# Second mixer: the input's low parts made in pairs behind four weight tiles, and the first exponential of the level loop made two gate copies sooner

**Profiler page.** One profiled execution on the slowest core, in us unless ns is written; L12 is line 12 of the kernel. 1 busy time (PEld: TensorE's weight loads), 2 busy tenths in 40 slices (PEclk: granted clock), 3 DMA queues, 4 the chain that ended last, 5 costly groups with the idle time before them and its releaser, 6 DMA issues.

```text
span 3265.5 us, 43785 instructions
## 1 busy us (share of the span) xinstructions
PE 3145.5 (96%) x15408; PEld 2521.3 (77%) x15408; DVE 1464.4 (45%) x2578; ACT 749.7 (23%) x1536; POOL 1906.6 (58%) x881
## 2 busy tenths in 40 slices
PE   7899999989999999998999999999999899999997
PEld 6688888868888877875588888887887558888886
DVE  3654530356542132876425444113287642544412
ACT  4411000432010123435601110012243550111001
POOL 4267777427777876001178777777600128877774
PEclk9999999999999999998999999999999899999998
DMA  3123223203322322111033332332211102232331
GB/s 120 46 86 97 96 97 97 68 30 105 97 96 97 100 82 91 46 46 52 14 97 97 99 96 96 97 98 78 84 46 48 51 20 96 92 105 96 96 97 71
DMA packets 71592, 263.16 MB, mean 81 GB/s; under 512 B 8064, under 2 KB 8064, under 8 KB 71296
## 3 DMA queue, kind: packets, MB, share of 16 engines
q1 hardware_dynamic: 71280, 259.53, 24.8%
q10 hardware_dynamic: 144, 1.45, 0.1%
HBM read 258.85 MB, written 2.10 MB: 80 GB/s over the span
## 4 chain that ended last, share of the span: by engine, by line
PE 56%; issue 21%; POOL 17%; DVE 4%; ACT 1%; POOLq 1%; DMA 0%; DVEq 0%; SPq 0%; ACTq 0%
PE bank L612 56%; POOL w_hi L1334 10%; POOL w_lo L1340 6%; DVE rope L1848 1%; DVE arena L1851 0%; DVE rope L1851 0%; DVE arena L2207 0%; DVE arena L1848 0%; PE bank L892 0%; DVE w_lo L2233 0%; ACT act_hi L1463 0%; DVE h_lo L1875 0%; POOL act_hi L1334 0%; DVE bank L1851 0%; DMA ring<-wstream 0%
## 5 line engine op out<-in xcount | busy, mean ns | idle before, releaser
L1334 POOL TENSOR_TENSOR w_hi<-ring,one 128x1024 fp32r<-128x1024 f32 x430 | 826.3, 1922 | 1279.2 <-PE bank L612 1224.1
L1340 POOL TENSOR_TENSOR w_lo<-ring,w_hi 128x1024 fp32r<-128x1024 f32 x422 | 1035.8, 2455 | 33.1
L612 PE MATMUL bank<-h_hi,w_hi 128*128 128x512 f32 x2256 | 895.8, 397 | 10.0 <-POOL w_lo L1340 5.3
L612 PE MATMUL bank<-h_hi,w_lo 128*128 128x512 f32 x2256 | 881.9, 391 | 0.0
L612 PE MATMUL bank<-h_lo,w_hi 128*128 128x512 f32 x2256 | 881.1, 391 | 0.0
L612 PE MATMUL bank<-act_hi,w_hi 128*128 128x512 f32 (+1 forms) x1392 | 516.1, 399 | 11.0 <-DVE act_lo L2085 9.2
L612 PEld LDWEIGHTS bank<-h_hi,w_hi 128*128 128x128 f32 x2256 | 424.4, 188 | 103.3 <-issue 9.4
L612 PEld LDWEIGHTS bank<-h_hi,w_lo 128*128 128x128 f32 x2256 | 424.1, 188 | 91.1
L612 PEld LDWEIGHTS bank<-h_lo,w_hi 128*128 128x128 f32 x2256 | 424.7, 188 | 85.7 <-issue 1.0
L612 PE MATMUL bank<-act_hi,w_lo 128*128 (+1 forms) x1120 | 441.8, 394 | 0.0
L612 PE MATMUL bank<-act_lo,w_hi 128*128 (+1 forms) x1104 | 416.4, 391 | 1.4 <-DVE act_lo L2414 1.4
(11 more groups left out here) (241 smaller groups left out, 3065.3 us busy)
## 6 DMA issues: line engine op xcount, KB each, us to landing
ring<-wstream SPq DMA_DIRECT2D x480, 512.0 KB, 3.5
par<-params SPq DMA_DIRECT2D x5, 656.5 KB, 4.8
x<-xT SPq DMA_DIRECT2D x4, 512.0 KB, 7.4
outT<-h SPq DMA_DIRECT2D x4, 512.0 KB, 2.7
cst<-const ACTq DMA_DIRECT2D x1, 1412.0 KB, 9.1
arena<-pos SPq DMA_DIRECT2D x1, 256.0 KB, 2.5
cst<-const SPq DMA_DIRECT2D x1, 24.5 KB, 2.4
```

What stands on the lines that cost most here:

```text
L612: return pe.matmul(out, lhsT, rhs, start=start, stop=stop)
L1334: return po.tensor_tensor(out, a, one.broadcast_to([P, n]), ALU.mult)
L1340: po.tensor_tensor(pair_[1], raw, pair_[0].bitcast(F32), ALU.subtract).then_inc(done.sem, 1)
```

**Timings so far.**

| | before |
|---|---|
| median of 3 runs | 3272.97 us (3264.53 to 3281.77) |
| the profiled execution | 3267.32 us, its span 3265.5 us |
| TensorE matmul busy | 3145.5 us, 96% |
| VectorE busy | 1464.4 us, 45% |
| ScalarE busy | 749.7 us, 23% |
| GpSimd busy | 1906.6 us, 58% |
| granted TensorE clock, mean | 0.982 |
| high part of a weight tile, L1334, mean | 1922 ns |
| low part of a weight tile, L1340, mean | 2455 ns |

**Computes.**

```python
h = rmsnorm(x, norm1_g[l])
(hq, hf, hi, hog, gq, gk, gv, glr, gog, nq_, nkc, nvc, ..., ngate, mgate) = split_cols(h @ w_in)
log_f = jnp.logaddexp(jnp.log(lbh), jnp.log1p(-lbh) + jax.nn.log_sigmoid(heads(hf, HG_HEADS)))
o_hg = chunked_gated_linear_attention(jax.nn.silu(heads(hq, HG_HEADS)), -jnp.expm1(log_f),
                                      heads(hi, HG_HEADS), log_f)
y_hg = head_rmsnorm(o_hg, hg_norm_g, h.dtype) * jax.nn.silu(hog)
y_gla = head_rmsnorm(o_gla, gla_norm_g, h.dtype) * jax.nn.silu(gog)
```

**Patch.** VectorE makes the eight low parts in four pairs; each pair first waits for one more product of the projection (the 4th to the 7th). ScalarE's exponential of the loop's very first level (u = 0, v = 1) is made right behind the copy of the gate block `("gog", 1)`, ahead of the copies of `("gog", 2)` and `("gog", 3)`, instead of at the loop's start. All other exponentials stay where they were.

```diff
--- before.py
+++ after.py
@@ -1664,8 +1664,21 @@
                     sc.wait_ge(*gl_s(l, i + 3))
                     sc.activation(m2["gk"][:, i, :], m2["gk"][:, i, :], ACT.Ln, bias=1.0).then_inc(gl_s.sem, 1)
 
+                def prefix_exp(u, v):
+                    m = (1 << v) >> 1
+                    c9, lf = 9 * u + v, LIN[u][3]
+                    if v == 1:
+                        sc.wait_ge(*(hf_l(l, u + 1) if u < 4 else gl_f(l, u - 3)))
+                    else:
+                        sc.wait_ge(*ln_p(l, 8 * u + v - 1))
+                    if c9 > 2:
+                        sc.wait_ge(*ln_q(l, c9 - 2))
+                    sc.activation(compact(m2["Eq"][c9 % 2], m), halves(lf, m, 1), ACT.Exp).then_inc(ln_e.sem, 1)
+
                 for key in YKEYS[17:BEFORE]:
                     copy_out(key)
+                    if key == ("gog", 1):
+                        prefix_exp(0, 1)
 
                 def out_copy(hd):
                     if hd >= 2:
@@ -1687,13 +1700,8 @@
                                 sc.wait_ge(*ln_k(l, c8 - 2))
                             sc.activation(compact(m2["Ek"][c8 % 2], m), halves(m2["X"], m, 0), ACT.Exp)\
                                 .then_inc(ln_f.sem, 1)
-                        if v == 1:
-                            sc.wait_ge(*(hf_l(l, u + 1) if u < 4 else gl_f(l, u - 3)))
-                        else:
-                            sc.wait_ge(*ln_p(l, c8))
-                        if c9 > 2:
-                            sc.wait_ge(*ln_q(l, c9 - 2))
-                        sc.activation(compact(m2["Eq"][c9 % 2], m), halves(lf, m, 1), ACT.Exp).then_inc(ln_e.sem, 1)
+                        if c9 > 1:
+                            prefix_exp(u, v)
                         if u > 0 and v in (1, 2):
                             high(2 * u - 1, v - 1)
                         if u > 0 and v == 3:
@@ -2159,6 +2167,8 @@
                     ve.scalar_tensor_tensor(low_part[:, j, :], x[:, j, :], par[:, PAR2["g_in"]][:, j:j + 1],
                                             bank[7][:, :], ALU.mult, ALU.mult).then_inc(hn.sem, 1)
                 for j in range(ND):
+                    if j % 2 == 0:
+                        ve.wait_ge(*y_mm(l, 4 + j // 2))
                     ve.wait_ge(*hh_t(l, j + 1))
                     ve.tensor_tensor(h_lo[:, j, :], low_part[:, j, :], h_hi[:, j, :].bitcast(F32), ALU.subtract)\
                         .then_inc(hh_l.sem, 1)
```

**Effect.** Change in run time: -0.23%.

The changed kernel took 3261.67 us (median of 19 runs, 3256.36 to 3266.9), the kernel before 3269.83 us (19 runs, 3258.36 to 3281.77). The ratio is 0.9977 with a 95% interval of 0.997 to 0.9985; of 3269.83 us that is 7.5 us faster, between 4.9 and 9.8.

What follows compares the result with a forecast made beforehand. TensorE, busy 96% of the span, was taken to set the pace, so only its waits could be won. Low parts 4.5 plus exponential 2.6 made 7 us sure, clock up to 4; 9 off 3273 gave 3264 us, range 3253 to 3276.

Steps and rivals of the forecast that it cites:

- The eight subtractions delay GpSimd, which delays TensorE: Second mixer, both layers: eight back-to-back VectorE subtractions lengthen GpSimd's weight-tile copy some 4.5 us; TensorE waits 3.24 us.
- the low parts, wanted six tiles later, could be late at no cost: Second mixer's weight tiles: making low parts later makes no consumer suffer, since they are wanted six tiles later.
- Each pair leaves TensorE a wait of 0.15 to 0.35 us, 1 us a layer: Low parts in four pairs: each leaves TensorE waiting 0.15 to 0.35 us, about 1 in all; net 2.2 us a layer.
- The exponential: its wait halves, 1.3 us a layer: Level loop's start: TensorE's 2.47 us wait goes, about 1.1 us appears one level later; net 1.3 us a layer, 2.6 both.
- The clock, up to 4 us back: Half clock after TensorE waits: 3 us may return in the second layer, perhaps 1 us with the exponential; up to 4.
- The sum of the prediction: Both layers: low parts 4.5 plus exponential 2.6 gives 7 us sure, up to 4 by clock; 9 taken off.

**Why the prediction was right, and where its steps were not.**

The prediction was 3264 us with a range of 3253 to 3276, "within 0.5%" the likeliest; the change measured 3261.67 us, 7.5 us or 0.23% faster (4.9 to 9.8). Total and direction held. Not every step did.

**Main cause.** Before the change VectorE ran eight multiplications and then, without a stop, the eight subtractions that make the low parts. GpSimd's copy of the next weight tile started 0.24 us after the first subtraction and took 6.42 us instead of 1.90; TensorE waited 3.24 us for that tile, in each layer. The change makes VectorE wait ahead of each pair of subtractions for the product that also releases a copy. The copy takes 1.90 us again, and the stretch from it to the first products of the level loop, the loop over head groups behind the projection, fell from 132.8 us (135.6 in the second layer, with some 6 us at half clock) to 129.26 in both. With this part alone the kernel was 4.9 us faster (2.0 to 7.9).

**The eight subtractions delay GpSimd, which delays TensorE: right,** with the sizes that were read (4.5 us of delay, 3.24 us of wait). That the low parts, wanted six tiles later, could be late at no cost held too.

**Each pair leaves TensorE a wait of 0.15 to 0.35 us, 1 us a layer: wrong.** This was the failed step. It took for granted that VectorE's time is always paid by GpSimd. Released by the same product, the copy starts 0.05 us ahead and the subtractions pay: a pair takes 5.19 us instead of 1.28, GpSimd is 0.32 us longer in one of its two operations, inside its slack of 1.07 us, and TensorE waits for nothing. So the part won 3.5 us a layer at full clock and not 2.2.

The reason behind the step, that short pieces are what helps, was also wrong. With all eight in one row behind a single wait, for the 5th product, the kernel took 3265.13 us, ratio 0.9977 (0.9965 to 0.9989), the same ratio as in pairs, and its row took turns with GpSimd for 16.60 us. With the row released as soon as GpSimd had made the parts of the 7th tile, so that VectorE was first by 0.94 us, the next copy took 2.11 us. With nothing but a wait for VectorE's own last multiplication, a stop of 0.1 us at the old place, it took 2.41 us and TensorE's wait was gone (this kernel and the one before it ran once each, and the readings are from both layers of their traces). What had cost 3.24 us was that VectorE had run nine instructions without a stop, eight multiplications and one subtraction, when the copy came. A stop does not open the whole row behind it: in a later row of twelve subtractions, with a stop of 1.25 us ahead, a copy that came behind six of them took 5.47 us.

The Trainium skill, page "SBUF — State Buffer", section "SBUF: two separate sides", says that VectorE and GpSimd share one pair of ports, that an instruction with two inputs in SBUF takes it as an exclusive lock, and that whoever starts first holds it for its whole instruction while the other is blocked. The traces agree where a subtraction that starts 0.05 us behind a copy of 1.90 us takes 2.39 us instead of 0.68. They differ in the kernel before, where the copy was held out by eight instructions in a row, not by one. There the measurement decides.

**The exponential: its wait halves, 1.3 us a layer: right in the mechanism.** The wait of 2.47 us went, one of 1.23 us came a level later (forecast 1.1), the added table loads hid in ScalarE's gap, and at full clock the stretch of the loop's first head group fell from 23.28 to 22.04 us. But in time this part alone gave nothing that could be measured: 3273.06 against 3272.81 us, ratio 1.0001 (0.9992 to 1.0009). Its two waits of 1.23 and 0.79 us were followed by matmuls of 0.63 us in place of 0.39, and the stretch took 23.64 us in the first layer. Whether it adds something beside the low parts (7.5 us faster with both, 4.9 with the low parts alone) the overlapping intervals leave open.

**The clock, up to 4 us back: the term with the worst basis.** In the profiled executions the second layer did get back 2.8 us behind the removed wait of 3.24 us. In four layers with that wait, two of the kernel before and two of the one with the exponential alone, the half clock followed it three times; in the twelve layers of the six kernels without it, never. But more was lost at the next waits. With the low parts in pairs alone the loop's start lost 3.7 and 2.2 us to the half clock in the two layers, where the kernel before had lost 0 and 0.65. So of the 9.8 us that its profiled execution won in the first stretch, 3.5 in one layer and 6.3 in the other, 4.6 were left, which fits the 4.9 us measured. That the removed wait is what made the later half clock longer is not shown. The sum of the prediction, 7 us of waits and some of up to 4 us of clock, came close in part by luck: the low parts gave more than was set down for them (7.0 us of waits, not 4.5), and the clock and the exponential less.

**What to carry to other kernels.**

Where a GpSimd instruction is several times its usual length, look at what VectorE ran beside it and at what ran ahead of that: six or nine VectorE instructions run without a stop shut GpSimd out until the row ended, and a wait ahead of the row, even on VectorE's own last instruction, ended that for a copy that came within the next two instructions. A wait at the head of a long row is of no use to a copy that comes in its middle. Put the work that has time behind the event that releases the other engine, in one row or in pairs, and let it be the one that is stretched. Count a removed wait of TensorE at full clock, and what the clock may give back as uncertain: here more was lost behind the next wait.

**What the runs showed of the hardware that was not expected.**

- The same eight subtractions took 4.90 us or 16.61 us, and GpSimd's copy beside them 6.42, 2.41 or 1.89 us, by nothing but a stop ahead of the row and where the copy fell behind it. How the flow is kept is not shown.
- A stop far ahead did not help. Later in each of the two layers VectorE makes twelve subtractions in one row, behind a stop of 1.25 us, and a copy comes 3.6 us into it, behind six of them. VectorE, GpSimd and TensorE, kernel before:

```profile
1617.10 2.50 DVE L2409 TENSOR_TENSOR act_hi<-arena,act_hi 128x512 fp32r<-128x512 f32 x4 [1.25 <-ACT act_hi L1800]
1619.51 2.49 DVE L2409 TENSOR_TENSOR act_lo<-arena,act_hi 128x512 fp32r<-128x512 f32 x4
1621.92 2.49 DVE L2409 TENSOR_TENSOR act_hi<-arena,act_hi 128x512 fp32r<-128x512 f32 x4
```

```profile
1620.69 5.47 POOL L1334 TENSOR_TENSOR w_hi<-ring,one 128x1024 fp32r<-128x1024 f32 x1 [12.22 <-PE bank L612]
```

```profile
1628.72 0.49 PE L612 MATMUL bank<-h_hi,w_hi 128*128 128x512 f32 x1 [2.67 <-POOL w_lo L1340]
```

  So it was in 15 of the 16 layers of the eight kernels. In those the copy started 0.02 to 0.03 us ahead of the seventh subtraction. In the sixteenth, the first layer of the kernel with the exponential alone, it started 0.05 us ahead of it, went first, and TensorE did not wait:

```profile
1625.90 1.90 POOL L1334 TENSOR_TENSOR w_hi<-ring,one 128x1024 fp32r<-128x1024 f32 x1 [12.19 <-PE bank L612]
```

  Where the copy came as close (0.02 us) but behind only one subtraction that had run unhindered, in the second layer of the kernel with eight in a row behind the 4th product, it took 2.45 us. So the number of instructions already run counts: behind one or two the copies got in, behind six and nine they did not, unless they came at just the right moment. Three to five are not in these traces. A wait inside the row of twelve, worth up to 2.67 us a layer by an estimate from TensorE's wait, was not tried.
- In the twelve layers with the exponential made sooner, the loop's first head group took 22.04 us once and 23.62 us or more eleven times, so waits as short as 1.23 and 0.79 us were nearly always followed by some time at half clock. In the kernel before, a longer wait of 2.47 us was followed by none in the first layer. What decides whether it comes is not shown.
